# Seven-product MLP: all low parts of the weights on GpSimd

**Profiler page.** How to read it: one execution, slowest core, us unless ns; L and a number is a source line. 1 busy time by engine, 2 the same in 40 slices (tenths; PEclk the granted TensorE clock), 3 DMA queues, 4 the chain that set the end, 5 groups by cost and what they waited for, 6 DMA issues and landing times. The chain is left out here.

```text
span 2635.2 us, 47436 instructions
## 1 busy us (share of the span) xinstructions
PE 2429.6 (92%) x18069; PEld 2296.6 (87%) x18069; DVE 1980.3 (75%) x3141; ACT 1028.1 (39%) x1843; POOL 1459.9 (55%) x1094
## 2 busy tenths in 40 slices
PE   7989998978999999998888996998888999999998
PEld 7989977978999999998847884877888999999998
DVE  6867677889948669489358988657889859488596
ACT  3010154455334244344034554544455244343345
POOL 5444324956867778676512410004856877678773
PEclk8999999989999999999989997999989999999999
DMA  7525456335261542520302235204324451633601
GB/s 213 97 80 103 134 149 193 85 141 161 87 223 46 193 157 77 206 77 21 115 19 81 88 91 188 69 1 129 115 115 125 161 177 33 235 103 127 212 17 65
DMA packets 306042, 310.34 MB, mean 118 GB/s; under 512 B 44294, under 2 KB 288650, under 8 KB 297882
## 3 DMA queue, kind: packets, MB, share of 16 engines
q1 hardware_dynamic: 280170, 299.01, 35.0%
q10 hardware_dynamic: 25648, 8.32, 2.5%
HBM read 242.70 MB, written 64.57 MB: 117 GB/s over the span
## 5 line engine op out<-in xcount | busy, mean ns | idle before, releaser
L2438 PE MATMUL ps<-operands,w_hi 128*128 128x258 f32 x8064 | 1324.3, 287 | 91.8 <-POOL w_lo L2390 48.8
L2438 PEld LDWEIGHTS ps<-operands,w_hi 128*128 128x128 f32 x8064 | 1127.6, 192 | 111.0 <-POOL w_lo L2390 62.2
L2438 PE MATMUL ps<-operands,w_lo 128*128 128x258 f32 x4032 | 820.3, 285 | 0.0
L2390 POOL TENSOR_TENSOR w_lo<-w_raw,w_hi 128x512 fp32r<-128x512 f32 x360 | 596.5, 1660 | 381.7 <-ACT w_hi L2481 381.7
L2438 PEld LDWEIGHTS ps<-operands,w_lo 128*128 128x128 f32 x4032 | 633.8, 192 | 0.0
L2386 POOL TENSOR_TENSOR w_raw<-weight_tiles 128x512 f32<-128x512 f32 x356 | 596.9, 1685 | 13.4 <-DMA weight_tiles<-in_w_out 13.4
L2481 ACT CAST w_hi<-w_raw 128x512 fp32r<-128x512 f32 x360 | 222.7, 620 | 536.7 <-PE ps L2438 328.0
L2585 DVE TENSOR_TENSOR resid<-resid,ps 128x516 f32<-128x516 f32 x480 | 308.2, 682 | 137.5 <-PE ps L2438 137.5
L2585 DVE TENSOR_TENSOR normed<-normed,ps 128x516 f32<-128x516 f32 x256 | 170.0, 686 | 153.9 <-ACT normed L2469 81.0
L541 POOL TENSOR_TENSOR w_hi<-w_raw,ones 128x256 fp32r<-128x256 f32 x144 | 117.4, 846 | 272.3 <-PE ps L552 231.1
L2626 DVE TENSOR_TENSOR operands<-operand_sums,operands 128x1032 fp32r<-128x1032 f32 x120 | 212.6, 1811 | 0.0
(11 more groups left out here) (575 smaller groups left out, 3307.3 us busy)
## 6 DMA issues: line engine op xcount, KB each, us to landing
operands<-mlp_operands SPq DMA_DIRECT2D x42, 2064.0 KB, 7.6
weight_tiles<-in_w_up SPq DMA_DIRECT2D x128, 256.0 KB, 3.3
weight_tiles<-in_w_down SPq DMA_DIRECT2D x128, 256.0 KB, 6.5
mlp_operands<-operands SPq DMA_DIRECT2D x14, 2064.0 KB, 7.7
w_raw<-in_w_in SPq DMA_DIRECT2D x36, 512.0 KB, 4.6
resid_spill<-resid SPq DMA_DIRECT2D x2, 4128.0 KB, 13.7
ml_inputs<-in_ring SPq DMA_DIRECT2D x16, 516.0 KB, 3.0
resid<-resid_spill SPq DMA_DIRECT2D x4, 2064.0 KB, 12.7
```

Of the source, the lines that this page charges most:

```text
L2390: nc.gpsimd.tensor_tensor(parts(w_part(m.w_lo, f)), w_temp(f), w_part(m.w_hi, f), ALU.subtract).then_inc(m.w_lo_summed.sem, 1)
L2438: last = nc.tensor.matmul(m.ps_pair[r][:, h * 512:h * 512 + QTR], parts(w[:, k]), parts(x[:, k, h * QTR:(h + 1) * QTR]), start=k == 0 and ...
```

**Timings so far.**

| | before |
|---|---|
| median of 3 runs | 2649.87 us (2643.21 to 2654.78) |
| profiled execution | 2637.47 us, span 2635.2 us |
| PE, matmul | 2429.6 us busy, 92% |
| DVE, VectorE | 1980.3 us busy, 75% |
| POOL, GpSimd | 1459.9 us busy, 55% |
| ACT, ScalarE | 1028.1 us busy, 39% |
| granted TensorE clock, mean | 0.963 |

**Computes.**

```python
def sq_relu_mlp(x, w_up, w_down):
    h = jax.nn.relu(x @ w_up)
    return (h * h) @ w_down
...
        # y = mixer output, D_MODEL = 1024, D_FF = 4096
        hp = hp + yp          # yp = y @ w_out
        hs = hs + ys
        hp = hp + sq_relu_mlp(rms_norm(hp, norm_mlp[layer]), w_up[layer], w_down[layer])
        hs = hs + sq_relu_mlp(rms_norm(hs, norm_mlp[layer]), w_up[layer], w_down[layer])
```

**Change tried.** The low parts of products 4 and 3 are made by GpSimd, in the order of the steps, between its weight sums; `weight_low` is gone from VectorE. One signal, `w_lo_set`, counts the low parts of all steps in place of two. GpSimd's wait before it writes a temporary buffer again, and SyncE's waits before it loads over a weight block, count on this signal. SyncE also waits for `half_used` at the end of the layer-0 part.

```diff
@@ -262,8 +262,7 @@
         self.added = signal("added")
         self.copied = signal("copied")
         self.w_summed = signal("w_summed")
-        self.w_lo_summed = signal("w_lo_summed")
-        self.w_lo_copied = signal("w_lo_copied")
+        self.w_lo_set = signal("w_lo_set")
         self.w_hi_set = signal("w_hi_set")
         self.op_hi_set = signal("op_hi_set")
         self.op_lo_set = signal("op_lo_set")
@@ -2117,10 +2116,6 @@
     return sum(weight_sum(f) for f in range(s))
 
 
-def copies_before(s):
-    return s - sums_before(s)
-
-
 def half_cols(t):
     return slice(t * HALF, (t + 1) * HALF)
 
@@ -2195,8 +2190,10 @@
     def temp_no(n):
         return {1: 2, 2: 1}.get(n, n % 4)
 
+    sum_steps = [f for f in range(STEPS) if weight_sum(f)]
+
     def temp_user(n):
-        return max((b for b in range(n) if temp_no(b) == temp_no(n)), default=None)
+        return max((sum_steps[b] for b in range(n) if temp_no(b) == temp_no(n)), default=None)
 
     def w_temp(f):
         n = temp_no(sums_before(f))
@@ -2318,14 +2315,14 @@
                     return
                 if product == 7:
                     sp.wait_ge(m.w_summed.sem, m.w_summed.at(sums_before(f) + 1))
-                    sp.wait_ge(m.w_lo_copied.sem, m.w_lo_copied.at(copies_before(f)))
+                    sp.wait_ge(m.w_lo_set.sem, m.w_lo_set.at(pi * PARTS_OF + 5 + q))
                     tile_in(pi + 1, 4 + q, 1)
                     tile_in(pi + 1, q, 1)
                 if product == 6:
                     sp.wait_ge(m.w_summed.sem, m.w_summed.at(sums_before(f) + 1))
                     tile_in(pi + 1, 4 + q, 0)
                 if product == 3:
-                    sp.wait_ge(m.w_lo_copied.sem, m.w_lo_copied.at(copies_before(f) + 1))
+                    sp.wait_ge(m.w_lo_set.sem, m.w_lo_set.at(f + 1))
                     tile_in(pi + 1, q, 0)
 
             for c in (6, 7):
@@ -2358,11 +2355,11 @@
                 if 0 <= t + 3 < STEPS:
                     next_tiles(t + 3)
             if layer == 0:
-                sp.wait_ge(m.w_lo_summed.sem, m.w_lo_summed.at(sums_before(STEPS)))
-                sp.wait_ge(m.w_lo_copied.sem, m.w_lo_copied.at(copies_before(STEPS)))
+                sp.wait_ge(m.w_lo_set.sem, m.w_lo_set.at(STEPS))
                 for slot, w_loaded in enumerate((m.w_loaded0, m.w_loaded1)):
                     sp.dma_start(m.raw[slot], w_in[:, :, IN1_QI + slot * P:IN1_QI + slot * P + P]).then_inc(w_loaded.sem, 16)
                 steps_done(sp, STEPS)
+                sp.wait_ge(m.half_used.sem, m.half_used.at(KT - 1))
 
         @block.gpsimd
         def _(pool):
@@ -2372,7 +2369,7 @@
                 if n in (2, 3):
                     pool.wait_ge(m.w_summed.sem, m.w_summed.at(n - 1))
                 if temp_user(n) is not None:
-                    pool.wait_ge(m.w_lo_summed.sem, m.w_lo_summed.at(temp_user(n) + 1))
+                    pool.wait_ge(m.w_lo_set.sem, m.w_lo_set.at(temp_user(n) + 1))
                 if f == 0:
                     pool.wait_ge(m.w_loaded0.sem, m.w_loaded0.at(16))
                     x, y = m.w_raw[:, 0, 0:HK], m.w_raw[:, 0, HK:]
@@ -2387,13 +2384,14 @@
 
             def low(f):
                 pool.wait_ge(m.w_hi_set.sem, m.w_hi_set.at(f + 1))
-                nc.gpsimd.tensor_tensor(parts(w_part(m.w_lo, f)), w_temp(f), w_part(m.w_hi, f), ALU.subtract
-                                        ).then_inc(m.w_lo_summed.sem, 1)
+                x = w_temp(f) if weight_sum(f) else w_block(f, W_TERMS[step_parts(f)[1]][0])
+                nc.gpsimd.tensor_tensor(parts(w_part(m.w_lo, f)), x, w_part(m.w_hi, f), ALU.subtract
+                                        ).then_inc(m.w_lo_set.sem, 1)
 
             for f in range(-2, STEPS):
                 if f + 2 < STEPS and weight_sum(f + 2):
                     add_tiles(f + 2)
-                if f >= 0 and weight_sum(f):
+                if f >= 0:
                     low(f)
             if layer == 0:
                 steps_done(pool, STEPS - 2)
@@ -2414,10 +2412,7 @@
 
             def step(s):
                 e, r = s // 4, s % 4
-                if weight_sum(s):
-                    pe.wait_ge(m.w_lo_summed.sem, m.w_lo_summed.at(sums_before(s) + 1))
-                else:
-                    pe.wait_ge(m.w_lo_copied.sem, m.w_lo_copied.at(copies_before(s) + 1))
+                pe.wait_ge(m.w_lo_set.sem, m.w_lo_set.at(s + 1))
                 if s >= 4:
                     if dve_adds(s - 4):
                         added(pe, s - 4)
@@ -2585,11 +2580,6 @@
                     last = V.tensor_tensor(to, to, product_bank(s), op)
                 last.then_inc(m.added.sem, 1)
 
-            def weight_low(f):
-                dve.wait_ge(m.w_hi_set.sem, m.w_hi_set.at(f + 1))
-                V.tensor_tensor(parts(w_part(m.w_lo, f)), w_block(f, W_TERMS[step_parts(f)[1]][0]), w_part(m.w_hi, f),
-                                ALU.subtract).then_inc(m.w_lo_copied.sem, 1)
-
             def add_blocks(e):
                 pi, product = op_parts(e)
                 (ja, ta), op, (jb, tb) = X_TERMS[product]
@@ -2657,8 +2647,6 @@
             for t in range(-3, STEPS + 2):
                 if 0 < t <= STEPS and dve_adds(t - 1):
                     add(t - 1)
-                if 0 <= t + 2 < STEPS and not weight_sum(t + 2):
-                    weight_low(t + 2)
                 if hid_step(t):
                     n, x, scale = hid_step(t)
                     V.drain()
@@ -2689,8 +2677,7 @@
     m.added.passed(added_by[STEPS])
     m.copied.passed(copied_by[STEPS])
     m.w_summed.passed(sums_before(STEPS))
-    m.w_lo_summed.passed(sums_before(STEPS))
-    m.w_lo_copied.passed(copies_before(STEPS))
+    m.w_lo_set.passed(STEPS)
     m.w_hi_set.passed(STEPS)
     for q in (m.op_hi_set, m.op_lo_set):
         q.passed(2 * len(formed_ops))
```

**After the run.** Run time stayed within half a per cent, up by 0.46%.

The changed kernel takes 2657.45 us, the median of 20 runs (2649.36 to 2667.94), and the kernel before 2645.95 us over 20 runs (2634.26 to 2656.93). The ratio is 1.0046, with a 95% interval of 1.0032 to 1.0060: about 12 us slower.

What follows compares the result with a forecast made beforehand. TensorE was taken to pace the MLP parts, GpSimd close behind and setting the later stretches after the change. A 36 us loss less a 20 us credit left 16 us more: 2666 us, range 2622 to 2710 us.

Steps and rivals of the forecast that it cites:

- TensorE sets the pace and GpSimd is close behind: MLP parts: TensorE takes 80.9 us or 85.5 us per 28-step stretch by two windows; GpSimd has 66.9 us of work.
- The two windows that were read: Two profiled 100 us windows, with 831 and 785 matmuls, read as 80.9 and 85.5 us a stretch for TensorE.
- GpSimd's work is 48 operations at 1.66 to 1.69 us, 80.2 us in 81 to 86: Each stretch: eight added low parts at 1.660 us bring GpSimd to 80.2 us within TensorE's 81 to 86 us.
- the opposite case, a faster kernel: GpSimd's operations shrink and it keeps up, early stretches give back 25 us: 2625 us; faster by over 0.5% had 0.32.
- Twelve later stretches lose 3 us each, 36 us: Other twelve stretches: GpSimd, with 6 us of hand-overs, sets 86 to 88 us instead of about 84; 36 us lost.
- The early stretches give back 20 us, half of the work taken from VectorE: About three early stretches per layer: VectorE loses 7.2 us of work each, 43 us in all; half credited, 20 us.
- 16 us slower in all: Whole kernel: 36 us lost in later stretches against 20 us credited in early ones leaves 16 us more.
- within 0.5%: Whole kernel: measured time within 0.5% of the kernel before, chance 0.20.
- slower by over 0.5%: Whole kernel: over 0.5% slower than the kernel before, chance 0.48.

**Why the prediction's direction was right and its sum was not.**

**The main cause.** The change is 12 us slower because a low part on GpSimd holds the path by which GpSimd and VectorE both read SBUF for about twice as long as one on VectorE, and while a down projection's operands are formed that path is full. Unhindered, GpSimd's subtraction takes 1.29 us and VectorE's 0.685 us. While VectorE forms a down stretch's operands, GpSimd's operations are back to back, two in three of those that meet an operation of VectorE with two SBUF inputs take longer, up to 2.36 us, and TensorE waits for weights, of products 1, 5 and 7 above all. An estimate from the trace shows how full the path is: in the first 70 us of the seventh stretch of layer 1, GpSimd starts 37 operations and VectorE 21 of 1032 columns with two SBUF inputs, and at their unhindered 1.29 and 1.22 us these make 73 us one after another. Each later down stretch went from 86.5 to 87.7 us to 90.0 us; every later up stretch stayed at 81.1 us. With VectorE's second SBUF inputs cut away in layer 1 (it formed an eighth of the operands' columns, and maxima over one input kept it busy), GpSimd's operations fell from 83.65 us for 50 to 61.90 us for 48 in a down stretch, and the stretch from 90.0 to 81.1 us (one execution of each). With only that half of the low parts moved that meets no operand work, the kernel took 0.9979 of its time before; with only the half that meets it, 1.0081.

The Trainium skill, in "SBUF — State Buffer", section "Who interferes with whom", says that a VectorE instruction with two SBUF inputs contends with a GpSimd instruction that reads SBUF, and one with at most one SBUF input outside its two-port modes does not. The traces here agree: 2.26 to 2.34 us, in the piece of the order of time shown, beside operand sums and low parts, 1.29 us beside additions from PSUM and beside one-input maxima. The same page of the Trainium skill, in section "SBUF: two separate sides", has whichever of the two starts first hold the shared ports for its whole instruction; the lengthening from 1.29 to 2.3 us, by about 1 us or most of one VectorE operation of 1.2 us, fits that, and so do the operations that met one and kept 1.3 us.

Point by point:

- *TensorE sets the pace and GpSimd is close behind.* Half right. In a later up stretch of the kernel before, TensorE set the pace and GpSimd was busy for 56.3 of 81.1 us, so not close; in a down stretch, at 70.1 of 86.7 us, TensorE already waited for it. The two windows that were read, one with 831 matmuls in 100 us and one with 785, were taken as one kind of stretch at two speeds. They lie mostly in two kinds of stretch: up at 81.1 us and down at about 86.6 us. (785 matmuls in 100 us make 85.6 us a stretch, 0.1 us more than was written.)
- *GpSimd's work is 48 operations at 1.66 to 1.69 us, 80.2 us in 81 to 86.* This step was mis-sized, because the mean mixes two durations. The median of its low parts, 1.298 us, was seen and used only for the opposite case, a faster kernel. In an up stretch the changed kernel's GpSimd is busy for 67.0 of 81.1 us and has time to spare; in a down stretch it is busy for 83.7 of 90.0 us.
- *Twelve later stretches lose 3 us each, 36 us.* The right size per stretch, on half of the stretches: six down stretches lose 3.2 us on average, 19 us in all, and six up stretches nothing.
- *The early stretches give back 20 us, half of the work taken from VectorE.* This step failed. The first three stretches of both layers took 589.7 us before and 589.2 us after. VectorE's own operations with two SBUF inputs got longer beside GpSimd's added ones: operand sums went from 1.601 to 1.808 us and operand low parts from 1.811 to 1.937 us on average, and of the 129.6 us taken off VectorE its busy time fell by 41 us only. The first stretch got shorter, by 2.3 and 1.0 us. The third, a down stretch, got longer by 1.5 and 1.9 us, although its mean granted clock rose from 0.96 and 0.98 to 1.00, the upper of its two levels throughout.
- *16 us slower in all.* The measured 12 us came near by luck: the credit of 20 us and the loss of 36 us were both too large, by 19 and 17 us. The forecast of 2666 us also counted from 2649.87 us, the median of three runs, where twenty give 2645.95. At 0.46% the change lies just inside "within 0.5%", which had a chance of 0.20, and not in "slower by over 0.5%", which had 0.48; its interval, 0.32 to 0.60%, reaches across that edge.
- *What the sum left out.* The profiled pair has 18 us more in the MLP parts, and the whole kernel only 12 us. Part of that goes with the granted clock: its mean over a run is 0.965 on average in the changed kernel's 20 runs, and 0.960 in 19 runs of the kernel before. Among runs with a mean of 0.962 to 0.964, six of each kernel, the changed one takes 2661.9 us and the one before 2638.1 us on average, 24 us apart. So a higher granted clock seems to hide part of the loss. The third stretch is one place where the clock was higher; what raised it is not shown.

**What to carry to other kernels.**

Moving an elementwise operation with two SBUF inputs from VectorE to GpSimd does not take it off the path that the two share; here it held that path for 1.29 us in place of 0.685 us. Before such a move, look at the spread of GpSimd's durations and not at their mean alone: a group that has operations of 1.3 us and of 2.3 us, as here, is held up in some places, and the order of time tells which stretches have room. The half of this move that lies where VectorE forms no operands cost nothing and gained 0.2%.

**What the runs showed of the hardware that was not expected.**

- Beside VectorE's additions of PSUM to SBUF, in steady use, GpSimd's operations kept 1.28 to 1.29 us: it is not VectorE's busy time but its second SBUF input that lengthens them. Beside maxima of 1.22 us over one SBUF input they stayed at 1.29 to 1.36 us in the piece shown, and under 1.5 us in the whole stretch.
- The holding up goes both ways. A pair of VectorE's two-input operations took 3.45 us in a down stretch, where the shortest single one took 1.218 us, and short ones of 128 columns took up to 0.91 us where others took 0.34 us.
- GpSimd took 1.29 us for a subtraction of 512 columns for which VectorE took 0.685 us, 1.9 times as long. The Trainium skill gives about the same ratio, 1.96 for an addition of 2048 elements, in "GPSIMD Engine Reference", section "Performance versus the Vector engine".
